# Short products of the first columns in two triangular inversions, and a new order of TensorE's steps in a recurrent scan

**Profiler page.** The page is one execution under the profiler, slowest core; times in us unless marked ns, Lnnn a source line. Parts: engine busy times, 40 slices in busy tenths (PEclk is TensorE's granted clock), DMA queues, the critical chain, the costliest instruction groups (busy, mean ns, idle before and its releaser), DMA issues.

```text
span 1798.8 us, 40661 instructions
## 1 busy us (share of the span) xinstructions
PE 1753.7 (97%) x16865; PEld 1688.9 (94%) x16865; DVE 1269.6 (71%) x2608; ACT 1040.2 (58%) x2068; POOL 22.9 (1%) x20
## 2 busy tenths in 40 slices
PE   8999999999999999999999999999998999999998
PEld 8999999999999999998899999999998787799998
DVE  7788687788686766488566765576647887567764
ACT  7656656656665555458456555555546766455553
POOL 0110000110000000000000000000000000000000
PEclk9999999999999999999999999999999999999999
DMA  7454455454454555542225555555555230035553
GB/s 258 157 207 165 165 187 178 160 168 163 156 187 147 173 183 179 176 141 95 72 72 176 176 177 179 175 175 181 180 177 190 71 130 4 4 128 191 198 191 128
DMA packets 77320, 279.64 MB, mean 155 GB/s; under 512 B 9040, under 2 KB 10448, under 8 KB 76624
## 3 DMA queue, kind: packets, MB, share of 16 engines
q1 hardware_dynamic: 77136, 277.03, 45.7%
HBM read 274.90 MB, written 1.05 MB: 153 GB/s over the span
## 4 chain that ended last, share of the span: by engine, by line
PE 88%; DVE 8%; ACT 3%; issue 1%; DMA 1%; SPq 0%; DVEq 0%; ACTq 0%
PE psum L414 25%; PE psum L415 25%; PE psum L416 25%; DVE weights_low L367 2%; ACT weights_high L362 1%; PE psum L737 1%; DVE arena L2803 1%; PE psum L3049 1%; PE psum L3062 1%; DMA weight_ring<-weights_in 1%; PE psum L758 1%; PE psum L3074 1%; PE psum L566 1%; DVE arena L2304 1%; PE psum L749 0%
## 5 line engine op out<-in xcount | busy, mean ns | idle before, releaser
L367 DVE TENSOR_TENSOR weights_low<-weight_ring,weights_high 128x512 fp32r<-128x512 f32 x1016 | 679.7, 691 | 391.8 <-ACT weights_high L362 380.1
L362 ACT ACTIVATE weights_high<-weight_ring 128x512 fp32r<-128x512 f32 x1016 | 617.7, 628 | 466.6 <-PE psum L416 427.9
L414 PE MATMUL psum<-ffn_normed_high,weights_high 128*128 128x272 f32 x1056 | 303.6, 287 | 1.3 <-DVE ffn_normed_low L659 1.3
L416 PE MATMUL psum<-ffn_normed_high,weights_low 128*128 128x272 f32 x1056 | 302.6, 287 | 0.0
L415 PE MATMUL psum<-ffn_normed_low,weights_high 128*128 128x272 f32 x1056 | 302.6, 287 | 0.0
L414 PE MATMUL psum<-first_normed_high,weights_high 128*128 128x256 f32 x1024 | 292.7, 286 | 1.0 <-DVE first_normed_low L1396 0.6
L415 PE MATMUL psum<-first_normed_low,weights_high 128*128 128x256 f32 x1024 | 285.6, 279 | 0.0
L416 PE MATMUL psum<-first_normed_high,weights_low 128*128 128x256 f32 x1024 | 285.6, 279 | 0.0
L414 PEld LDWEIGHTS psum<-ffn_normed_high,weights_high 128*128 128x128 f32 x1056 | 198.9, 188 | 3.1 <-issue 2.6
L414 PEld LDWEIGHTS psum<-first_normed_high,weights_high 128*128 128x128 f32 x1024 | 193.6, 189 | 8.4 <-issue 5.5
L415 PEld LDWEIGHTS psum<-ffn_normed_low,weights_high 128*128 128x128 f32 x1056 | 198.9, 188 | 0.1
(11 more groups left out here) (494 smaller groups left out, 3621.4 us busy)
## 6 DMA issues: line engine op xcount, KB each, us to landing
weight_ring<-weights_in SPq DMA_DIRECT2D x507, 512.0 KB, 3.5
consts<-const_in SPq DMA_DIRECT2D x1, 1895.0 KB, 7.6
arena<-vec_in SPq DMA_DIRECT2D x1, 1536.0 KB, 9.3
arena<-first_in SPq DMA_DIRECT2D x1, 1280.0 KB, 6.3
arena<-vec_in SPq DMA_DIRECT2D x1, 1152.0 KB, 6.1
residual<-x_in SPq DMA_DIRECT2D x2, 544.0 KB, 4.8
normed<-arena SPq DMA_DIRECT2D x64, 16.0 KB
out<-normed SPq DMA_DIRECT2D x4, 256.0 KB, 2.4
```

Source lines behind the costliest of these rows:

```text
L362: return nc.scalar.activation(WH[:, n % HIGHS, half], W[:, n % RING, half], ACT.Copy)
L367: return nc.vector.tensor_tensor(WL[:, n % RING, half], W[:, n % RING, half], WH[:, n % HIGHS, half].bitcast(F32), ALU.subtract)
L414: nc.tensor.matmul(psum, WH[:, n % HIGHS, cols], high, start=start, stop=False)
L416: return nc.tensor.matmul(psum, WL[:, n % RING, cols], high, start=False, stop=stop)
```

**Old kernel.**

| what | value |
|---|---|
| time, median of 3 runs | 1800.2 us (1798.79 to 1800.64) |
| the profiled execution: its own time, its span | 1800.57 us, 1798.8 us |
| granted TensorE clock, mean | 0.997 |
| PE / VectorE / ScalarE busy | 97% / 71% / 58% of the span |
| the chain that ended last: PE, VectorE, ScalarE | 88%, 8%, 3% |
| the delta rule's rounds | 847 to 876 us of the span |
| the scan | 1479 to 1577 us of the span |

**Reference program.**

```python
lower = jnp.where(strict, jnp.einsum('bhnid,bhnjd->bhnij', kb, k) * decay, 0.0)
rhs = jnp.concatenate([v * beta[..., None], kb * egc], axis=-1)
sol = lax.linalg.triangular_solve(lower, rhs, left_side=True, lower=True, unit_diagonal=True)
```

```python
def step(S, inp):
    r_t, w_t, k_t, v_t, a_t, b_t = inp
    sa = jnp.einsum('bhvk,bhk->bhv', S, a_t)
    S = S * w_t[:, :, None, :] + sa[..., None] * b_t[:, :, None, :] + v_t[..., None] * k_t[:, :, None, :]
    return S, jnp.einsum('bhvk,bhk->bhv', S, r_t)
```

**Change tried.** The rounds' products take only the columns that the next step uses. In the rounds at levels 2 to 16, `pe_ax` and `pe_xax` (and the delta rule's) stream 32 of X's 64 columns against the same 64 x 64 stationary operands, and their results lie densely in half the PSUM; at level 32, `pe_ax` takes 32 stationary and 32 streamed columns, and `pe_xaxt` is a product of 32 x 32 x 32. `dve_ax` masks 256 elements in a partition and no longer 512. `dve_xt`, one instruction before, becomes two of 32 partitions. Chunk 0's last round stays whole. Beside that, the three engines' steps are put in another order.

```diff
 def pe_delta_ax(pe, i):
     pe.wait_ge(inverse["x_new"], i + 1)
     for m, o in items():
-        mm = nc.tensor.matmul(X_ITEMS[half(o), place(m)], DU[side(m, o), m], DX[side(m, o), x_place(m, o)], start=True, stop=True)
+        gram, x = DU[side(m, o), m], DX[side(m, o), x_place(m, o)]
+        if LEVELS[i] < TQ:
+            mm = nc.tensor.matmul(FIRST_ITEMS[half(o), place(m)], gram, first_columns(x, LEVELS[i]), start=True, stop=True)
+        else:
+            mm = nc.tensor.matmul(FIRST_ITEMS[lower(o), place(m)], gram[:, TQ:TC], x[:, 0:TQ], start=True, stop=True)
     mm.then_inc(inverse["ax_ready"], 1)
...
+TQ = 32
+def first_columns(v, b):
+    return v.rearrange("p (m two b) -> p m two b", two=2, b=b)[:, :, 0]
+def short(c, i):
+    return LEVELS[i] < TQ and i == R_ROUNDS[c] - 1
+def lower(k):
+    return slice(k % 2 * TC + TQ, k % 2 * TC + TC)
+def upper(k):
+    return slice(k % 2 * TC, k % 2 * TC + TQ)
...
 def pe_ax(pe, c, i):
...
     for k, o in heads():
-        mm = nc.tensor.matmul(X_PS[lane(k), across(k, o)], GR[c % 3][half(o), o, k, 0], RX[c % 2][half(o), k], start=True, stop=True)
+        gram, x = GR[c % 3][half(o), o, k, 0], RX[c % 2][half(o), k]
+        if short(c, i):
+            mm = nc.tensor.matmul(X_PS[lane(k), across(k, o)], gram, x, start=True, stop=True)
+        elif LEVELS[i] < TQ:
+            mm = nc.tensor.matmul(FIRSTS_PS[lane(k), across(k, o)], gram, first_columns(x, LEVELS[i]), start=True, stop=True)
+        else:
+            mm = nc.tensor.matmul(FIRSTS_PS[lower(k), across(k, o)], gram[:, TQ:TC], x[:, 0:TQ], start=True, stop=True)
 def dve_ax(dve, c, i):
...
+        if c >= 2 and i == 0:
+            dve.wait_ge(rs["xaxt_ready"], c - 1)
+        mask = first_columns(mask, b).unsqueeze(1).broadcast_to([P, KC, TQ // b, b])
+        nc.vector.tensor_tensor(Y_FIRSTS[c % 2].rearrange("p k (n b) -> p k n b", b=b), FIRSTS_PS.rearrange("p k (n b) -> p k n b", b=b), mask,
+                                ALU.mult).then_inc(inverse["ax_taken"], 1)
+        return
...
 def pe_xax(pe, c, i):
...
-        mm = nc.tensor.matmul(X_PS[half(o), SLOT[k]], RXT[c % 2][lane(k), across(k, o)], RY[lane(k), across(k, o)], start=True, stop=True)
+        mm = nc.tensor.matmul(FIRSTS_PS[half(o), SLOT[k]], RXT[c % 2][lane(k), across(k, o)], Y_FIRSTS[c % 2][lane(k), across(k, o)], start=True, stop=True)
 def pe_xaxt(pe, c):
...
+        if c:
+            mm = nc.tensor.matmul(PS[upper(k), XAXT_BANK, across(k, o) * TQ:(across(k, o) + 1) * TQ], Y_FIRSTS[c % 2][lower(k), across(k, o)],
+                                  RXT[c % 2][lower(k), across(k, o), TQ:TC], start=True, stop=True)
 def dve_xt(dve, c):
...
+    if c:
+        for k in range(2):
+            x = RXT[c % 2][upper(k), :, TQ:TC]
+            product = PS[upper(k), XAXT_BANK, 0:KC * TQ].rearrange("p (k t) -> p k t", t=TQ)
+            step = nc.vector.tensor_tensor(x, x, product, ALU.subtract)
+        step.then_inc(rs["xt_new"], 1)
+        return
 # pe_rwkv_scan
     for c in range(R_LAST):
         n, m, makes = c + 1, c + 2, c + 2 <= R_LAST
         pe_turn_x(pe, n, 0)
+        pe_ax(pe, n, 0)
         pe_xaxt(pe, c)
-        pe_ax(pe, n, 0)
+        pe_xax(pe, n, 0)
         if makes:
             pe_grams(pe, m, 0)
-        pe_xax(pe, n, 0)
-        pe_u(pe, c)
         pe_turn_x(pe, n, 1)
         pe_ax(pe, n, 1)
+        pe_u(pe, c)
+        pe_xax(pe, n, 1)
         if makes:
             pe_keys(pe, m)
-        pe_xax(pe, n, 1)
-        pe_state(pe, c)
         pe_turn_x(pe, n, 2)
         pe_ax(pe, n, 2)
+        if c:
+            pe_y_state(pe, c)
+        pe_xax(pe, n, 2)
+        pe_state(pe, c)
         if makes:
             pe_grams(pe, m, 1)
-        pe_xax(pe, n, 2)
-        if c:
-            pe_y_state(pe, c)
         pe_turn_x(pe, n, 3)
         pe_ax(pe, n, 3)
+        if makes:
+            pe_values(pe, m)
+        pe_xax(pe, n, 3)
         if c:
             pe_y_own(pe, c)
-        pe_xax(pe, n, 3)
-        if makes:
-            pe_values(pe, m)
         pe_turn_x(pe, n, 4)
         pe_ax(pe, n, 4)
         if c:
             pe_y_sums(pe, c)
         pe_ur(pe, n)
 # act_rwkv_scan, from the middle of a chunk
         act_turned_x(act, n, 2)
-        if c + 3 <= R_LAST:
-            act_pack(act, c + 3, 0)
+        if makes:
+            act_clear(act, m)
...
         act_turned_x(act, n, 3)
+        if c + 3 <= R_LAST:
+            act_pack(act, c + 3, 0)
         if makes:
-            act_clear(act, m)
+            act_values(act, m)
+        act_turned_x(act, n, 4)
         if c:
             act_y(act, c)
-        act_turned_x(act, n, 4)
-        if makes:
-            act_values(act, m)
-        if c:
             act_y_root(act, c)
 # dve_rwkv_scan
         dve_ur(dve, c)
+        dve_ax(dve, n, 0)
         dve_xt(dve, c)
-        dve_ax(dve, n, 0)
         for i in (0, 1):
             dve_bonus_gate(dve, c, i)
...
         dve_x(dve, n, 1)
-        dve_state(dve, c, 0)
-        dve_ax(dve, n, 2)
-        dve_state(dve, c, 1)
         dve_bonus_gate(dve, c, 4)
         if c >= 2:
             dve_y_bonus(dve, c - 1)
+        dve_ax(dve, n, 2)
         dve_x(dve, n, 2)
+        dve_state(dve, c, 0)
         if makes:
             dve_grams(dve, m, 1)
+        dve_state(dve, c, 1)
         dve_ax(dve, n, 3)
```

More of the change, by code:

```diff
@@ L1915, in build @@
         INV_PS = PS.rearrange("p b n -> p (b n)")
-        X_ITEMS = INV_PS[:, 6 * 512 - ITEMS // 2 * TC:6 * 512 + ITEMS // 2 * TC].rearrange("p (m t) -> p m t", t=TC)
+        FIRST_ITEMS = INV_PS[:, 6 * 512 - ITEMS // 2 * TQ:6 * 512 + ITEMS // 2 * TQ].rearrange("p (m t) -> p m t", t=TQ)
+        DY_FIRSTS = DY.rearrange("p m t -> p (m t)")[:, 0:ITEMS * TQ].rearrange("p (m t) -> p m t", t=TQ)
         CROSS_BANK, XT_BANKS, XT_SPLIT = 4, (7, 4), 8
@@ L1976, in pe_delta_xax @@
             for m, o in items():
-                y, xt = DY[half(o), place(m)], DXT[half(o), xt_place(m, o)]
+                at = xt_place(m, o)
                 if i < len(LEVELS) - 1:
-                    mm = nc.tensor.matmul(X_ITEMS[side(m, o), product_place(m, o)], xt, y, start=True, stop=True)
-                else:
-                    at = xt_place(m, o)
-                    mm = nc.tensor.matmul(XT_ITEMS[at // XT_SPLIT][1][half(o), at % XT_SPLIT], y, xt, start=True, stop=True)
+                    mm = nc.tensor.matmul(FIRST_ITEMS[side(m, o), product_place(m, o)], DXT[half(o), at], DY_FIRSTS[half(o), place(m)],
+                                          start=True, stop=True)
+                else:
+                    mm = nc.tensor.matmul(XT_ITEMS[at // XT_SPLIT][1][upper(o), at % XT_SPLIT, 0:TQ], DY_FIRSTS[lower(o), place(m)],
+                                          DXT[lower(o), at, TQ:TC], start=True, stop=True)
             mm.then_inc(inverse["xax_ready"], 1)
@@ L2380, in dve_delta_ax @@
             dve.wait_ge(inverse["ax_ready"], i + 2)
-            mask = const("partners_half")[:, (1 + i) * TC:(2 + i) * TC].unsqueeze(1).broadcast_to([P, ITEMS, TC])
-            nc.vector.tensor_tensor(DY, X_ITEMS, mask, ALU.mult).then_inc(inverse["ax_taken"], 1)
+            b = LEVELS[i]
+            mask = first_columns(const("partners_half")[:, (1 + i) * TC:(2 + i) * TC], b).unsqueeze(1).broadcast_to([P, ITEMS, TQ // b, b])
+            nc.vector.tensor_tensor(DY_FIRSTS.rearrange("p m (n b) -> p m n b", b=b), FIRST_ITEMS.rearrange("p m (n b) -> p m n b", b=b), mask,
+                                    ALU.mult).then_inc(inverse["ax_taken"], 1)
         def dve_delta_xax(dve, i):
@@ L2390, in dve_delta_xax @@
                     x = firsts(DX[:, o:ITEMS:2], b)
-                    step = nc.vector.tensor_tensor(x, x, firsts(X_ITEMS[:, o * CHUNKS:(o + 1) * CHUNKS], b), ALU.subtract)
+                    product = FIRST_ITEMS[:, o * CHUNKS:(o + 1) * CHUNKS].rearrange("p m (n b) -> p m n b", b=b)
+                    step = nc.vector.tensor_tensor(x, x, product, ALU.subtract)
             else:
                 for ms, psum in XT_ITEMS:
-                    x = seconds(DXT[:, ms], b)
-                    step = nc.vector.tensor_tensor(x, x, seconds(psum, b), ALU.subtract)
+                    for o in range(2):
+                        x = DXT[upper(o), ms, TQ:TC]
+                        step = nc.vector.tensor_tensor(x, x, psum[upper(o), :, 0:TQ], ALU.subtract)
             step.then_inc(inverse["x_new"], 1)
@@ L2919, in build @@
         SLOT = [k % 2 * (KC // 2) + k // 2 for k in range(KC)]
+        FIRSTS_PS = FLAT_PS[:, 512 - KC // 2 * TQ:512 + KC // 2 * TQ].rearrange("p (k t) -> p k t", t=TQ)
+        Y_FIRSTS = [RY.rearrange("p k t -> p (k t)")[:, at:at + KC * TQ].rearrange("p (k t) -> p k t", t=TQ) for at in (0, KC * TQ)]
         XT_BANK, TURN_BANK, XAXT_BANK, UR_BANK, Y_BANK = 2, 3, 5, 6, 7
@@ L3066, in dve_ax @@
             dve.wait_ge(inverse["ax_ready"], DELTA_AX + rounds_before(c) + i + 1)
```

(23 more changed lines are left out.)

**Forecast.** TensorE was taken to bound the kernel where the change acts. Savings of 4.3 + 1.0 + 2.0 less new waits of 2.4 and 0.8 gave about 4 us less: 1796.0 us, between 1791.0 and 1800.2 in 8 cases of 10.

**After the run.** New time over old: 1.0025, so close to no change.

The changed kernel takes 1803.45 us (median of 13 executions, 1798.12 to 1809.01), the kernel before 1799.47 us (13 executions, 1798.40 to 1801.47). It is slower by 4.0 us in the median and by 4.6 us in the mean; the ratio of the means is 1.0025, with a 95% interval from 1.0016 to 1.0035.

| mean clock of the execution | executions | times in us |
|---|---|---|
| 0.997 | 2 | 1798.12, 1798.64 |
| 0.993 to 0.994 | 6 | 1802.89 to 1804.94 |
| 0.991 to 0.992 | 5 | 1806.18 to 1809.01 |

A forecast was written before the change was run, and what follows sets the result against it.

The forecast's parts named there:

- 4.3 us of shorter products in the scan: Scan, TensorE: shorter ax, xax and xaxt steps save about 1.1 us a chunk, 4.3 us in four chunks.
- 1.0 us in the delta rule: Delta rule, TensorE: its step of 0.74 us shrinks like the scan's, about 1.0 us saved in all.
- 2.0 us of shorter and better filled waits: TensorE's waits for the masking shrink from 0.69 to 0.42 us and the new order fills some: 2 us saved.
- 2.4 and 0.8 us of new waits: Scan, TensorE: sums wait for ScalarE, 0.8 us in three chunks; second gram waits for xt, 0.4 us in two.
- the streamed columns set the price of a step: TensorE steps: doubted, as the stationary side has its own price; if streaming alone set it, about 1790 us.
- The new wait of the sums: Scan: output sums wait for two ScalarE passes of 0.60 us behind a turn, about 0.8 us in three chunks.
- The prediction's other 0.8 us: Scan: second gram waits for xt, two VectorE instructions of 0.42 us behind the masking, about 0.4 us in two chunks.
- The other side: Short products give only xaxt's share, VectorE and ScalarE hold TensorE about 9 us more: 1804 us; slower given 0.08.

**Why the prediction was wrong.**

**What happened.** The main cause of the slower time is TensorE's clock. In the changed kernel the granted clock falls from 2.4 to 1.2 GHz for several microseconds of the scan in most executions: 11 of 13 stood at a mean clock of 0.991 to 0.994, the kernel before at 0.995 to 0.997. This costs about 4 us in the median. With throwaway products put into TensorE's waits, and nothing else changed, the clock stayed at 0.995 to 0.997 in all 11 executions and the changed kernel took 1799.59 us, not 1803.45. What is left without the clock is a draw of two parts. The short products give 2.85 us: with the old order, and throwaway products to hold the clock, the kernel took 1796.79 us against 1799.64 us. The new order takes as much back, 2.80 us: 1799.59 us with it against 1796.79 us without, both with throwaway products, though in partly different places. These steps, -2.85, +2.80 and +3.86 us, lead from one kernel to the next, so they must add up to about the 4.0 us measured, and that they do tests nothing. Nor would the clock alone have made the kernel slower than before: the short products in the old order, without throwaway products, fell to the lower level too and took 1800.54 us, against 1800.05 us for the kernel before.

**The step that failed: a sum of steps all at one clock.** The prediction put 4.3 us of shorter products in the scan, 1.0 us in the delta rule and 2.0 us of shorter and better filled waits against 2.4 and 0.8 us of new waits, and priced every TensorE step at 2.4 GHz. No term stood for a change of the level, since the scan of the kernel before shows 1.00 throughout. Of the 7.45 us between the 1796.0 us forecast and the 1803.45 us measured, 3.86 us are the clock's; the rest, 3.6 us, is mostly that the products and the filled waits were put too high, as shown below. The stretch that lost most in the profiled execution, the last chunk, needs 14.22 us from its second turn to its fifth (1559.87 to 1574.09); with throwaway products, at the full level, the same stretch is 10.54 us (1556.51 to 1567.05). At the head of the scan, from the making of chunk 1's values to the turn that opens chunk 1's rounds, it is 7.08 us (1487.73 to 1494.81) against 4.44 us (1487.25 to 1491.69). That profiled execution took 1807.04 us, more than the median.

**Which part brings the half clock.** At the head of the scan the short products do. With them in the old order, 10 of 11 executions had a mean clock of 0.993 to 0.995, the kernel stood at 1800.54 us, and the profiled execution fell at the head and again while chunk 1 was inverted. The new order with whole products never left 0.996 to 0.997 in 11 executions. At the scan's head the two kernels have the same order and the same waits within 0.03 us; the changed one streams half the columns between them, and the clock falls there. The fall in the last chunk is another matter: in the profiled executions it is there only with both parts of the change, and neither the short products in the old order nor the new order with whole products shows it. A wait of about that length does not bring it by itself either: at the end of the scan TensorE waits 1.29 us in the kernel before (ahead of 1576.13 us), and the clock stays at 1.00. The Trainium skill's page "TensorE: Matmul & The Clock Gate", section "What's actually happening", says that a gate lets TensorE's clock through at one of two rates by how busy the engine has lately been. The trace agrees with the two levels (0.50 and 1.00), and the throwaway products with the direction. Why the mean clock of the changed kernel differs from execution to execution, 0.997 in two and 0.991 in others, was not settled.

**Smaller products: right in kind, too large in size.** The prediction doubted that the streamed columns set the price of a step, and that was right: halving them alone took a step of the scan from 0.62 to 0.60 us, estimated 0.57; halving the stationary columns too took it to 0.38 us, estimated 0.40. The last round's second product came to 0.66 us from 1.01, estimated 0.55. By these rows, with a round's second product at 0.60 us too, as it is where it follows without a wait, a chunk gives 8 x 0.02 + 0.24 + 0.35, about 0.75 us and not 1.1, and four chunks 3.0 us. The delta rule gives 0.6 us and not 1.0: from its first turn to the product behind its last round it takes 29.01 us (846.25 to 875.26) for 29.63 (846.45 to 876.08). Of that 0.4 us come from VectorE's masking in the last round, which TensorE waits for (0.40 for 0.79 us), and only 0.2 us from the steps on TensorE, 0.71 to 0.72 for 0.74 us. Together that is 3.6 us. The measured 2.85 us, or 3.8 us in the one execution of the old order that kept its clock without throwaway products (1796.26 us against 1800.05 us), leaves little room for the 2.0 us put down for shorter and better filled waits. The masking for which TensorE waits in the last chunk did get shorter, 0.44 for 0.70 us, but a gain of 2.0 us does not show.

**The new wait of the sums: right, and the price of the order.** In the new order ScalarE squares the output only behind its copy of the last turn, and TensorE's sums of the squares wait for both; the prediction put 0.8 us on this in each of three chunks. In the changed kernel the sums start 1.85 us after that turn, with the short products in the old order 1.04 us: 0.8 us. With the squaring put back ahead of the copy, the new order with whole products went from 2.4 us above the kernel before (1802.42 against 1800.05 us) to its level (1799.64 against 1799.64 us). The rest of the new order with whole products neither gave nor took anything that shows. The prediction's other 0.8 us, for a gram that waits for the last subtraction of an inversion, now in two instructions, was not tested by itself: with whole products that subtraction is one instruction.

**The other side.** The prediction's way to a slower time was that the products give little and the other engines hold TensorE, 1804 us. The time was near, the way was not: the products gave 2.85 us, and the 2.8 us for which the new order holds TensorE were already in the sum, as 2.4 and 0.8 us. That 1803.45 us lies near 1804 is luck.

**What to carry to other kernels.**

When work is taken off TensorE in a stretch where it also waits for others, the sum must be made at both clock levels: look at the granted clock in windows of a microsecond, and at the mean clock of every execution beside its time. A spread that grows from 3 to 11 us in steps of 4 to 5 us is a sign of it, and a few throwaway products in waits that are there anyway, each group shorter than its wait, tell the clock from the waits. Here a shorter product needed both its operands shortened: with 64 stationary columns, 32 streamed ones cost nearly what 64 do, 0.60 for 0.62 us a step, whether in the changed kernel's trace they lie in blocks of 2 (at 1495.40 us) or of 8 (at 1521.97 us).

**What the runs showed of the hardware.**

- The half clock lasts and costs very differently: about 3.4 us twice in the profiled execution of the short products in the old order, 7 and 10 us in that of the changed kernel. The steps that lie wholly in it take 1.7 to 1.9 times as long: a turn 1.11 us for 0.59 to 0.66, an ax 1.01 for 0.60, the output from the state 1.63 for 0.88.
- Instructions in four quarters of the array follow one another closely: 32 with 32 stationary and 32 streamed columns in 0.38 us, 12 ns each. The last round's second product, 32 instructions of 32 rows and 32 columns whose tiles lie in two of the quarters, took 0.66 us, 21 ns each.
- On VectorE an operation on 32 partitions of 256 elements took 413 ns, one on 128 partitions 422 ns: cut by partitions into two, this operation costs double.
